# The place of VectorE's queued work within a pair of attention steps

### What does this kernel compute?

```python
for l in range(DEPTH):
    h = rmsnorm(x, norm_mix_g[l])
    proj = h @ w_in[l]                       # q/k/v of branch A, q/k/v of branch B, two gates
    qa, ka, va, qb, kb, vb, ga, gb = split(proj)
    qa, ka, qb, kb = per-head rmsnorm of each
    ya = dilated_mixer(qa, ka, va, biases_a)                 # 3 dilated windows, 8 heads
    yb = banded_attention(qb, kb, vb, bias_b, sink=sink_b)   # +-128 tokens, 8 heads on 2 k/v heads
    x = x + (sigmoid(ga) * (ya @ w_a) + sigmoid(gb) * (yb @ w_b)) @ w_out[l]
    x = x + (silu(h2 @ w_gate) * (h2 @ w_up)) @ w_down       # h2 = rmsnorm(x)
    x = x + sigmoid(h3 @ w_pg) * (p[l] @ w_pp)               # h3 = rmsnorm(x)
# attention: exp(q.k + bias) summed against [v, 1], divided by the summed denominator
```

### What does the change do?

In each pair of steps VectorE's queue is run behind the product of this pair and the sums of the pair before, and ahead of the second stretch of fill matmuls. It was run ahead of the product.

```diff
@@ run_slots
                 run_queue(act_q, act_credit, 1.3)
                 fill.run(rate)
                 issue_stats(slot[0])
-                run_queue(dve_q, dve_credit, sts[0]["spare"])
                 if g < len(pairs):
                     put("mult", w=w)
                 if g > 0:
...
                         if st["last"]:
                             grp["sums"] = st["pv_at"]
                             grp["post"](grp)
+                run_queue(dve_q, dve_credit, sts[0]["spare"])
                 fill.run(rate)
                 run_queue(act_q, act_credit, 0.5)
                 before = w
```

### What did one profiled run look like?

The page is one execution under the profiler, slowest core; times in us unless marked ns, Lnnn a source line. Parts: engine busy times, 40 slices in busy tenths (PEclk is TensorE's granted clock), DMA queues, the critical chain, the costliest instruction groups (busy, mean ns, idle before and its releaser), DMA issues.

```text
span 2264.0 us, 33538 instructions; the slowest of 8 cores (2256.0 to 2264.0 us)
## 1 busy us (share of the span) xinstructions
PE 2091.5 (92%) x11296; PEld 1025.9 (45%) x11296; DVE 1130.2 (50%) x1647; ACT 936.1 (41%) x1527; POOL 186.6 (8%) x201
## 2 busy tenths in 40 slices
PE   5888879999999999999988887799999999999998
PEld 1565533434444444444445664244444444444443
DVE  3688775555421221125865877755555212211376
ACT  4589795444221001112656887934533110011132
POOL 4110000010100000000130100000000100000000
PEclk9999999999999999999999999999999999999999
DMA  9652332464735202621253431534636622062113
GB/s 234 108 74 51 54 94 38 56 101 76 104 39 79 38 1 35 82 38 29 76 126 76 69 72 26 112 42 62 118 41 93 88 29 38 1 83 34 26 34 137
DMA packets 238911, 153.43 MB, mean 68 GB/s; under 512 B 88539, under 2 KB 216699, under 8 KB 238715
## 3 DMA queue, kind: packets, MB, share of 16 engines
q0 software_dynamic: 152240, 85.01, 29.7%
q1 hardware_dynamic: 86508, 66.28, 10.0%
HBM read 211.07 MB, written 21.00 MB: 103 GB/s over the span
## 4 chain that ended last, share of the span: by engine, by line
PE 78%; ACT 9%; issue 5%; DVE 3%; DMA 3%; ACTq 0%; POOL 0%; DVEq 0%; SPq 0%; POOLq 0%
PE ps L1334 27%; PE ps L1347 13%; PE ps L1230 13%; PE ps L1320 4%; PE ps L1359 4%; PE ps L1309 4%; PE ps L1298 4%; PE ps L1280 3%; ACT YP L1448 3%; PE ps L1241 2%; ACT G L1455 2%; DMA ring<-w_in 1%; PE ps L1220 1%; ACT sq L1417 1%; PE ps L1368 1%
## 5 line engine op out<-in xcount | busy, mean ns | idle before, releaser
L1334 PE MATMUL ps<-hT,ring 128*128 128x512 bf16 x2816 | 608.8, 379 | 0.0
L1230 PE MATMUL ps<-hT,ring 128*128 128x512 bf16 x1856 | 488.4, 389 | 30.3 <-ACT scr L1466 16.1
L1334 PEld LDWEIGHTS ps<-hT,ring 128*128 128x128 bf16 x2816 | 275.5, 98 | 332.3
L1474 ACT ACTIVATE scr<-ps 128x512 f32<-128x512 f32 x176 | 95.6, 595 | 629.8 <-PE ps L1334 629.8
L1666 DVE TENSOR_TENSOR G<-ps,scr 128x512 bf16<-128x512 f32 x176 | 113.4, 686 | 465.6 <-PE ps L1334 465.6
L1448 ACT ACTIVATE YP<-ps 128x512 bf16<-128x512 f32 x504 | 271.2, 590 | 151.7 <-PE ps L1280 149.1
L1347 PE MATMUL ps<-G,YP 128*128 128x512 bf16 x1408 | 305.2, 379 | 0.0
L1230 PEld LDWEIGHTS ps<-hT,ring 128*128 128x128 bf16 x1856 | 179.3, 100 | 211.1 <-issue 58.8
L1347 PEld LDWEIGHTS ps<-G,YP 128*128 128x128 bf16 x1408 | 137.8, 98 | 166.1
L1584 DVE TENSOR_TENSOR YP<-YP,Ebuf 128x1024 bf16<-128x1024 bf16 x252 | 173.8, 690 | 66.8 <-ACT YP L1448 64.5
L1298 PE MATMUL ps<-YP,G 128*128 128x128 bf16 (+2 forms) x1272 | 158.0, 255 | 46.1 <-DVE YP L1584 22.6
(11 more groups left out here) (94 smaller groups left out, 1866.9 us busy)
## 6 DMA issues: line engine op xcount, KB each, us to landing
ring<-w_in POOLq DMA_DIRECT2D x42, 512.0 KB, 9.2
X<-x SPq DMA_DIRECT2D x16, 1024.0 KB, 16.2
YP<-w_ffn_down POOLq DMA_DIRECT2D x8, 1408.0 KB, 18.5
ring<-w_ffn_gate POOLq DMA_DIRECT2D x20, 512.0 KB, 7.8
ring<-w_ffn_up POOLq DMA_DIRECT2D x20, 512.0 KB, 9.5
ring<-w_out POOLq DMA_DIRECT2D x8, 1024.0 KB, 10.8
xscr<-X SPq DMA_DIRECT2D x8, 1024.0 KB, 4.2
X<-xscr SPq DMA_DIRECT2D x8, 1024.0 KB, 13.0
```

The source lines that it names most:

```text
L1230: mm = e.matmul(psb[bank["b"]][:, :], lhsT=it["lhsT"], rhs=it["rhs"], start=(k == 0), stop=(k == 7))
L1334: mm = e.matmul(psb[bank["b"]][:, :], lhsT=it["W"][:, wi, k, it["mi"] * 128:(it["mi"] + 1) * 128], rhs=hc(k, n), start=(k == 0), stop=(k = ...
L1474: e.activation(out=scr[it["ris"][n]][:, :], in_=psb[bank["b"]][:, :], func=AF.Silu).then_inc(sem[bank["free"][0]], 1)
```

### How long did it take before?

| | before |
|---|---|
| median of 3 runs, us | 2266.6 (2265.39 to 2267.6) |
| the profiled execution, us | 2265.6 |
| its span on the slowest core (core 5), us | 2264.0 |
| spans of the eight cores, us | 2256.0 to 2264.0 |
| granted TensorE clock, mean by core | 0.981 to 0.987 |
| PE busy, us | 2091.5 (92%) |
| DVE busy, us | 1130.2 (50%) |
| ACT busy, us | 936.1 (41%) |

### What happened to the run time?

New time over old: 1.0429, so slower.

| | before | after |
|---|---|---|
| time, us | 2266.6 | 2367.3 |
| ratio, 95% interval | | 1.0429 (1.0376 to 1.0482) |
| the profiled span on the slowest core, us | 2264.0 | 2365.3 |
| PE busy, us | 2091.5 | 2124.8 |
| PE idle (span less busy), us | 172.5 | 240.5 |

The kernel became about 100 us slower. Nearly half of the loss (46.5 us) is there when branch A of the first layer ends. A like part (47.5 us) arises in branch A of the second layer, between its first product (1199.0 us before, 1249.0 us after) and the first branch B sum (1416.0 and 1513.5 us).

A forecast was written before the change was run, and what follows sets the result against it. In attention no engine is full; a loop of short waits between PE, ACT and DVE sets the pace. A 17 us loss against a 5 to 8 us gain gave about +10 us: 2276 us, range 2256 to 2298.

The forecast's parts named there:

- a cycle of sums, queue, product: VectorE's order in attention: claimed to stay this cycle, with only the queued item's age changing, about one pair of steps later.
- 24 waits of 1.4 us: Fill matmuls waiting for late bank releases, 12 per layer estimated, each for sum and release: 34 us of loss.
- the half that was to be hidden: Half of the 34 us of release waits, claimed to fall within waits TensorE had anyway, leaving 17 us.
- 5 to 8 us for products that start earlier: Gain over both layers: queued items no longer waiting for ScalarE let products start earlier; TensorE waited 22.6 us for products.
- The strongest way to the other side: Banks seldom all three held, releases have slack, only earlier products count: about 2259 us; faster was given 0.27.
- the forecast 10 us: Net change of the whole kernel, slower by about 10 us; slower was given 0.60.

### Why was the prediction right in direction and wrong in size?

**Main cause, as measured.** VectorE's queue holds divisions of finished heads and bank releases (a projection is scaled, or v copied, out of a bank that TensorE's fill matmuls need next). Moving the queue behind the product and the sums cost 100 us in two halves that nearly add up. With the divisions alone moved the kernel took 2316.6 us and with the releases alone 2310.7 us, 49 and 43 us more than the 2267.4 us of before in the same measurement. The divisions came to stand beside a sum in 32 of 32 cases instead of 8; TensorE's waits for releases rose from 10.0 to 75.2 us.

**The half that the prediction did not have.** It said that VectorE's order is a cycle of sums, queue, product and stays that cycle, and that only the age of the queued item changes. The cycle does stay. But in branch A, after the first four pairs of steps of each two heads, only every second pair ends a group, so only every second gap between two products holds a sum (0.68 us), and the two divisions (1.14 us each) come at a fixed phase to it. Before, 8 of the 32 pairs of line 1609 divisions stood in a gap with a sum; after the change 32 of 32 do. That is counted in the two instruction orders. Such a gap with its product is 0.69 + 0.68 + 2 x 1.14 = 3.65 us of DVE work, where before a pair of steps took 2.61 us on the mean (80 products of branch A in the first layer, from 89.69 to 295.82 us). The shift by one pair hit the full gap every time. With the divisions alone moved, and a further pair later, 6 of 32 stood beside a sum, and the kernel took 2269.1 us, 1.0011 of before (1.0000 to 1.0022). So lateness costs next to nothing here, and the phase costs about 49 us. One thing these two runs do not separate: with the divisions in the bad phase their gaps also held more releases (34 against 16 with the further pair), and the waits for releases were 19.3 us against 10.0 before. In the changed kernel itself those gaps hold 16 releases, as many as before.

**The half that was mis-sized.** The prediction named the mechanism: a fill matmul meets its bank where it always did, and the release now stands behind product and sums. It took 24 waits of 1.4 us, 34 us, and hid half of them, which left 17 us. With the releases alone moved, these waits rose by 41.8 us, to 42 waits of 1.23 us each: the 34 us were near. What failed is the half that was to be hidden. TensorE's idle time rose by 33.9 us, so only about 8 of the 42 us were made up by other waits that shrank (4.9 of them by the wait for products), and its matmuls took 9.6 us longer, which makes up the 43 us (means of the six cores whose trace holds all 11,296 matmuls). Handing the bank to the fill one stretch later took 14.2 us off those waits and 12.5 us off the time. In the changed kernel the waits are 43 with 75.2 us, 1.75 us each and up to 4.5. They are longer because DVE runs in order, so a release also waits for the divisions ahead of it: the longest wait for a release of line 1566, 4.27 us, ended behind a product, a sum, two divisions and the release. A stall passes on through TensorE's order. The next scores stand behind the stalled fill, so ACT's idle time for scores went from 149.1 to 237.3 us, and DVE's for exponentials from 64.5 to 213.4 us. Whether a later release would cost something even where no matmul waits for it stays open: no run with later releases got these waits below 37.6 us.

The Trainium skill, "Perfetto Trace Analysis", Per-engine timelines, calls ACT and DVE strictly first-in first-out, and "TensorE: Matmul & The Clock Gate", Part 3, The mechanism, says that matmuls stay in program order. The trace after agrees: at that 4.27 us wait ScalarE's part of the release was done by 194.64 us, but the release began at 197.01 us, behind the two divisions; the score banks were free at 195.60 us, and the score matmuls came at 201.17 us, behind the fill.

**The gain that was lost again.** The prediction set 5 to 8 us for products that start earlier. With the releases alone moved, TensorE's wait for products did fall, from 22.6 to 17.7 us; whether because products came earlier or because TensorE came to them later is not shown. With the divisions alone moved it rose to 42.1 us, and in the changed kernel to 33.1 us, so the divisions in the full gap took back more than was gained.

**What was not in the sum at all.** The sum had waits only. After the stalls the granted clock fell (0.58 over 5 us behind the 4.27 us stall, against 1.00 before), and the same 11,296 matmuls took 33.3 us longer, a third of what the span grew by. It goes with the stalls: in the kernel with the divisions alone moved and a further pair later, where TensorE waits 5.0 us in all for releases, the busy time is back at 2095.3 us, against 2091.5 before.

**The strongest way to the other side**, releases with slack and earlier products alone (about 2259 us), is refuted by the 43 us that the releases cost alone. That cost also bears out the direction: the mechanism that the prediction named would by itself have made the kernel slower, by four times the forecast 10 us.

### What carries over to other kernels?

In a software pipeline whose engines run in order, moving queued work by one step is not neutral because the cycle of kinds stays the same: count what stands between two critical instructions after the shift, item by item, with the period of the less frequent work (here a sum in every second gap). When a result that another engine waits for is moved, move its consumer's place with it, or price the whole queue ahead of it. And do not take half of TensorE's new stalls as hidden: with the releases moved alone about a fifth was, and the slow matmuls after the stalls (9.6 us) cost a little more than was hidden.

### What did the runs show of the hardware?

The lower clock after a stall was not expected to weigh so much: 68.0 us more idle time came with 33.3 us more busy time for the same matmuls. In the shown case five 128x128 matmuls of line 1298 took 1.06 us after the stall, where before five took 0.60 us (timeline at 209.91 us), and the granted clock was back at 1.00 in the stretch from 205 us.

The Trainium skill, "TensorE: Matmul & The Clock Gate", Part 1, has the slow clock as the resting state that activity releases. The traces agree: 0.58 behind the stall, 1.00 in the same stretch of the kernel that had none.

The divisions of line 1609 take 1.14 us and those of line 1635 0.69 us, both for 64x512 elements of the same types; only the first read both of their inputs through transposed views. The releases of line 1566 show the same: the 24 of branch A, which read through such views, take 1.06 us, and the 32 of branch B, which do not, 0.74 us. That the transposed views are the reason fits both, but no run changed the views alone.
